# A hybrid attention and pooling block on eight cores: order of the work in the first stage, a weight fetch, table pieces and buffer names

## What was changed

The order of chunk 0's part is changed: the fourth piece of Wk is converted ahead of chunk 1's first two tiles, the square sum and scaling of chunk 2's first tiles move behind the last HT write of chunk 1 and behind K products, and two K blocks change places with work on chunk 1's tiles. The load of Wp leaves the constants (place 3 of the order) for the beginning of place 2. No table pieces are converted at place 6, the halo chunk; they continue at place 7 and end one place later. Each half of a V tile (`Vs`) and each block of K (`KTs`, `KMs`) gets a name of its own for the scheduler, and the stores read all of the names.

```diff
-        def evac(eng, dst, src, reads, writes):
+        def evac(eng, dst, src, reads, writes, over=()):
             if eng == 'vector':
-                S.op('vector', lambda e: e.tensor_copy(dst(), src()), reads=reads, writes=writes)
+                S.op('vector', lambda e: e.tensor_copy(dst(), src()), reads=reads, writes=writes, over=over)
             else:
-                S.op('scalar', lambda e: e.copy(dst(), src()), reads=reads, writes=writes)
+                S.op('scalar', lambda e: e.copy(dst(), src()), reads=reads, writes=writes, over=over)
...
-                    S.op('gpsimd', lambda e: e.dma_start(out=Wp[:], in_=w_pool_v), writes=['Wp'], dma='wp')
...
                         if ci < NCH:
-                            evac(ev1(), lambda kdst=kdst: kdst(0, 8), lambda ksrc=ksrc: ksrc(8), [PS(pb)], [('KTs', hs)])
+                            evac(ev1(), lambda kdst=kdst: kdst(0, 8), lambda ksrc=ksrc: ksrc(8), [PS(pb)], [('KTs', hs, fc)])
...
-                         reads=[('KTs', hs)], writes=[('kT_d', ci)], dma=('sK', hs))
+                         reads=[('KTs', hs, fc) for fc in range(KC)], writes=[('kT_d', ci)], dma=('sK', hs))
...
                         evac(ev1(), lambda vs=vs, cg=cg: Vs[vs][:, cg * 8:(cg + 1) * 8, 0:64],
-                             lambda pb=pb: banks[pb][:, :].rearrange('p (a b) -> p a b', a=8), [PS(pb)], [('Vs', vs)])
+                             lambda pb=pb: banks[pb][:, :].rearrange('p (a b) -> p a b', a=8), [PS(pb)], [('Vs', vs, cg)], over=[('Vs', vs)])
...
-                             reads=[('Vs', vs)], writes=[('v_d', t)], dma=('sV', vs))
+                             reads=[('Vs', vs), ('Vs', vs, 0), ('Vs', vs, 1)], writes=[('v_d', t)], dma=('sV', vs))
...
@@ -702,36 +701,36 @@
                 p1_wcast(1)
                 p1_K(0, [0, 1])
                 p1_wcast(2)
+                p1_wcast(3)
+                p1_K(0, [2, 3])
                 p1_front(1, 0)
-                p1_K(0, [2, 3])
-                p1_wcast(3)
                 p1_front(1, 1)
                 p1_K(0, [4, 5])
                 p1_T(1, 0)
-                p1_K(0, [6])
                 p1_HTevac(1, 0)
                 p1_front(1, 2)
+                p1_K(0, [6])
                 p1_T(1, 1)
-                p1_K(0, [7])
                 p1_HTevac(1, 1)
                 p1_front(1, 3)
-                p1_wcast(4)
+                p1_K(0, [7])
+                p1_keep(0)
                 p1_T(1, 2)
                 p1_HTevac(1, 2)
-                p1_keep(0)
-                p1_sum(2, 0)
+                p1_wcast(4)
                 p1_wcast(5)
                 p1_VU(0, 0, (0,))
                 p1_T(1, 3)
-                p1_scale(2, 0)
                 p1_HTevac(1, 3)
                 for j in range(1, 4):
                     p1_VU(0, j, (0,))
-                p1_sum(2, 1)
+                p1_sum(2, 0)
                 p1_K(1, [0, 1])
+                p1_scale(2, 0)
                 p1_wcast(6)
                 p1_wcast(7)
                 p1_K(1, [2, 3])
+                p1_sum(2, 1)
                 for j in range(4):
                     p1_VU(0, j, (1,))
...
@@ -743,6 +742,8 @@
                     nxt = order[idx + 1] if idx + 1 < len(order) else None
                     ntn = chunks[nxt][1] if nxt is not None else 0
                     p1_keep(ci)
+                    if idx == 2:
+                        S.op('gpsimd', lambda e: e.dma_start(out=Wp[:], in_=w_pool_v), writes=['Wp'], dma='wp')
                     if idx == 3:
                         p1_consts()
                     if idx == 7:
@@ -758,7 +759,7 @@
                             p1_HTevac(nxt, j)
                         if idx > 1 or j > 1:
                             p1_K(ci, [2 * j, 2 * j + 1])
-                        if idx >= 2 and j % 2 == 1 and tpi < len(pieces):
+                        if idx >= 2 and idx != 6 and j % 2 == 1 and tpi < len(pieces):
                             p1_table(tpi); p1_table(tpi + 1)
```

More of the change, by code:

```diff
@@ L599, in p1_K @@
                         if ci < NCH:
-                            evac(ev1(), lambda kdst=kdst: kdst(0, 8), lambda ksrc=ksrc: ksrc(8), [PS(pb)], [('KTs', hs)])
+                            evac(ev1(), lambda kdst=kdst: kdst(0, 8), lambda ksrc=ksrc: ksrc(8), [PS(pb)], [('KTs', hs, fc)])
                         else:
-                            evac('scalar' if fc % 2 else 'vector', lambda kdst=kdst: kdst(0, 4), lambda ksrc=ksrc: ksrc(4), [PS(pb)], [('KTs', hs)])
-                            evac('scalar' if fc % 2 else 'vector', lambda kdst=kdst: kdst(4, 4), lambda ksrc=ksrc: ksrc(4), [PS(pb)], [('KTs', hs)])
-                            evac('scalar' if fc % 2 else 'vector', lambda fc=fc: KMs[:, fc, :], lambda pb=pb: banks[pb][:, 256:384], [PS(pb)], ['KMs'])
+                            evac('scalar' if fc % 2 else 'vector', lambda kdst=kdst: kdst(0, 4), lambda ksrc=ksrc: ksrc(4), [PS(pb)], [('KTs', hs, fc)])
+                            evac('scalar' if fc % 2 else 'vector', lambda kdst=kdst: kdst(4, 4), lambda ksrc=ksrc: ksrc(4), [PS(pb)], [('KTs', hs, fc)])
+                            evac('scalar' if fc % 2 else 'vector', lambda fc=fc: KMs[:, fc, :], lambda pb=pb: banks[pb][:, 256:384], [PS(pb)], [('KMs', fc)])
                     if fcs[-1] < KC - 1:
@@ L607, in p1_K @@
                     S.op('gpsimd', lambda e, hs=hs, ci=ci: e.dma_start(out=kT_d[ci], in_=KTs[hs][:]),
-                         reads=[('KTs', hs)], writes=[('kT_d', ci)], dma=('sK', hs))
+                         reads=[('KTs', hs, fc) for fc in range(KC)], writes=[('kT_d', ci)], dma=('sK', hs))
                     if ci == NCH:
-                        S.op('gpsimd', lambda e: e.dma_start(out=km_d, in_=KMs[:]), reads=['KMs'], writes=['km_d'], dma='sKM')
+                        S.op('gpsimd', lambda e: e.dma_start(out=km_d, in_=KMs[:]), reads=[('KMs', fc) for fc in range(KC)], writes=['km_d'], dma='sKM')
                 vslot = {}
@@ L642, in p1_VU @@
                                 out=VH[vh][:], in0=vsrc(), scalar1=flg[:, f:f + 1], scalar2=None, op0=ALU.mult),
-                                 reads=[('Vs', vs), 'flg'], writes=[('VH', vh)])
+                                 reads=[('Vs', vs), ('Vs', vs, 0), ('Vs', vs, 1), 'flg'], writes=[('VH', vh)])
                             for hh in range(2):
```

## The computation

```python
h = rms_norm(x, norm_g)
u, g_pool, q, k, v, g_na = jnp.split(h @ w_in, splits, axis=-1)
pool_out = pool_mixer(u, w_pool, pool_scale) * jax.nn.silu(g_pool)
# pool_mixer: windows of 2, 4, 8, 16 tokens, mean minus the token, then w_pool per channel group, then pool_scale
na_out = neighborhood_attention(q, k, v, rpb, meta_bias) * jax.nn.silu(g_na)
# each token attends to 8 rows x 16 columns around it and to the 16 meta tokens,
# softmax(q k / 8 + bias) v, 16 heads of 64
y = rms_norm(x + jnp.concatenate([pool_out, na_out], axis=-1) @ w_out, final_g)
```

## Where the time went without the edit

| | before |
|---|---|
| time, median of 3 runs | 1762.98 us (1759.71 to 1766.43) |
| profiled execution, time | 1759.94 us |
| profiled execution, span of the slowest core (core 1) | 1758.4 us |
| spans of the eight cores | 1739.4 to 1758.4 us |
| granted clock of TensorE, mean by core | 0.984 to 0.992 |
| TensorE busy | 1690.5 us (96%) |
| VectorE busy | 998.7 us (57%) |
| ScalarE busy | 821.0 us (47%) |

### Profiler output for the unedited kernel

The page is one execution under the profiler, slowest core; times in us unless marked ns, Lnnn a source line. Parts: engine busy times, 40 slices in busy tenths (PEclk is TensorE's granted clock), DMA queues, the critical chain, the costliest instruction groups (busy, mean ns, idle before and its releaser), DMA issues.

```text
span 1758.4 us, 39342 instructions; the slowest of 8 cores (1739.4 to 1758.4 us)
## 1 busy us (share of the span) xinstructions
PE 1690.5 (96%) x13896; PEld 874.5 (50%) x13896; DVE 998.7 (57%) x1907; ACT 821.0 (47%) x1219; POOL 124.6 (7%) x202
## 2 busy tenths in 40 slices
PE   8898999999999999999999998999999999999998
PEld 3344544444455555655666654444444444444443
DVE  4344443442466675766777765555665566556654
ACT  4355656331256765677777762332333233323332
POOL 0012021111100000000000020000000000000000
PEclk9899999999999999999999999999999999999999
DMA  9689668673555566566533469634464345524421
GB/s 273 206 237 294 216 208 266 184 193 123 165 155 135 164 168 187 152 182 175 146 122 98 129 211 275 186 105 118 127 173 143 94 124 162 165 83 137 138 96 61
DMA packets 163814, 289.21 MB, mean 164 GB/s; under 512 B 70627, under 2 KB 92643, under 8 KB 155047
## 3 DMA queue, kind: packets, MB, share of 16 engines
q1 hardware_dynamic: 110167, 155.04, 30.6%
q0 software_dynamic: 37184, 95.66, 18.8%
q10 hardware_dynamic: 16272, 35.99, 6.6%
HBM read 194.90 MB, written 100.90 MB: 168 GB/s over the span
## 4 chain that ended last, share of the span: by engine, by line
PE 77%; DMA 6%; issue 5%; ACT 4%; DVE 4%; SPq 2%; ACTq 1%; POOL 0%; DVEq 0%; POOLq 0%
PE bankpair L433 19%; PE bankpair L949 9%; PE bankpair L407 9%; PE bankpair L380 9%; PE bankpair L593 7%; PE bankpair L625 7%; PE bankpair L926 6%; PE bankpair L1061 4%; PE bankpair L1030 3%; ACT sb_PT L1036 2%; DMA sb_Wp<-w_pool 2%; SPq L479 2%; DMA at_s<-sb_ATT 1%; PE bankpair L1049 1%; DVE sb_PT L1042 1%
## 5 line engine op out<-in xcount | busy, mean ns | idle before, releaser
L1036 ACT ACTIVATE sb_PT<-bankpair 128x1024 bf16<-128x1024 f32 (+1 forms) x368 | 318.9, 921 | 152.4 <-PE bankpair L1030 112.1
L433 PE MATMUL bankpair<-sb_Wo,sb_MIX 128*128 128x512 bf16 x1536 | 337.0, 381 | 3.0 <-DVE sb_MIX L417 3.0
L433 PEld LDWEIGHTS bankpair<-sb_Wo,sb_MIX 128*128 128x128 bf16 x1536 | 151.0, 98 | 187.1 <-issue 8.6
L1042 DVE TENSOR_TENSOR sb_PT<-sb_PT,sb_FT 128x1024 bf16<-128x1024 bf16 (+1 forms) x264 | 174.7, 667 | 107.5 <-ACT sb_PT L1036 104.8
L949 PE MATMUL bankpair<-sb_Wz,sb_HT 128*128 128x512 bf16 x768 | 195.2, 382 | 3.1 <-ACT sb_PM L979 2.7
L926 PE MATMUL bankpair<-sb_HT,sb_Wq 128*128 128x512 bf16 x768 | 196.1, 384 | 2.1 <-DVE sb_QT L217 2.0
L593 PE MATMUL bankpair<-sb_HT,sb_Wk 128*128 128x512 bf16 (+1 forms) x832 | 192.2, 386 | 4.8 <-DVE sb_HT L580 3.7
L625 PE MATMUL bankpair<-sb_Wv,sb_HT 128*128 128x512 bf16 x816 | 186.7, 383 | 2.7 <-DVE sb_Wv L217 2.7
L380 PE MATMUL bankpair<-sb_HT,sb_Wg 128*128 128x512 bf16 x768 | 181.5, 379 | 0.0
L441 ACT ACTIVATE sb_junk<-sb_Y 128x1024 bf16<-128x1024 f32 x48 | 50.7, 1057 | 266.5 <-DVE sb_Y L436 266.5
L407 PE MATMUL bankpair<-sb_HT,sb_Wg 128*128 128x512 bf16 x768 | 167.7, 379 | 0.0
(11 more groups left out here) (104 smaller groups left out, 1758.4 us busy)
## 6 DMA issues: line engine op xcount, KB each, us to landing
sb_X<-xall SPq DMA_DIRECT2D x51, 512.0 KB, 6.4
sb_XR<-xall SPq DMA_DIRECT2D x48, 512.0 KB, 3.8
y<-sb_O POOLq DMA_DIRECT2D x48, 512.0 KB, 2.9
sb_HT<-hT_s SPq DMA_DIRECT2D x23, 1024.0 KB, 7.7
sb_KR<-kT_s SPq DMA_DIRECT2D x14, 1024.0 KB, 7.1
sb_UW<-u_s SPq DMA_DIRECT2D x54, 256.0 KB, 9.5
kT_s<-sb_KTs POOLq DMA_DIRECT2D x13, 1024.0 KB, 9.3
v_s<-sb_Vs POOLq DMA_DIRECT2D x49, 260.0 KB, 3.9
```

Source lines behind the costliest of these rows:

```text
L433: S.op('tensor', lambda e, po=po, kc=kc, cg=cg, j=j: e.matmul(banks[po][:, :], MIX[:, kc, j * 128:(j + 1) * 128], Wo[kc // 4][:, kc % 4, c ...
L1036: S.op('scalar', lambda e: e.activation(out=PT[ps][0:nk, bi, :, 0:n].rearrange('p (a b) q -> p a b q', a=2), in_=bank2[sp][0:nk, :].rearra ...
L1042: S.op('vector', lambda e: e.tensor_tensor(out=PT[ps][0:nk, bi, :, 0:n], in0=PT[ps][0:nk, bi, :, 0:n], in1=bl['E'](hs), op=ALU.mult), read ...
```

## Forecast, written ahead of the run

TensorE, 96% busy, was taken to bound the kernel almost everywhere, so only its first-stage waits and lowered clock could be won. The terms 3.7 + 3 + 4.8 + 6 + 5 = 22.5 us gave 1,740 us, range 1,730 to 1,755.

## On the chip

The edit saved 1.1% of the run time.

| | before | after |
|---|---|---|
| time, median of 5 runs | 1759.71 us | 1738.26 us |
| profiled execution, time | 1759.94 us | 1737.08 us |
| span of the slowest core | 1758.4 us (core 1) | 1735.5 us (core 6) |
| spans of the eight cores | 1739.4 to 1758.4 us | 1720.1 to 1735.5 us |
| granted clock, mean by core | 0.984 to 0.992 | 0.992 to 0.996 |

The ratio of after to before is 0.9892, with a 95% interval of 0.9861 to 0.9924: 1.1% faster, some 19 us. Executions in which the cores of one die were granted a lower clock are left out of every ratio here, and in the trace of one experiment (Wp alone) the four cores of such a die are left out of the means.

What follows compares the result with a forecast made beforehand.

Steps and rivals of the forecast that it cites:

- 8 for the clock: First stage: time regained from the lowered clock, 3 us in chunk 0's part and 5 us over the later 160 us.
- chunk 1's K product waits for the last HT write: Chunk 0's part: the write goes ahead of scaling chunk 2's first tile; 3.7 us of wait, 3 us of clock.
- The fold's wait of 4.8 us for the pooling weights: At the fold: Wp, fetched a chunk earlier and ahead of the folding matrix, should be there; 4.8 us.
- The halo chunk: table pieces on ScalarE hold up its square sums: Transposes wait 7.1 us for HT writes, nearly all in and after the halo chunk; without pieces there, 6 us won.
- The names remove waits that TensorE does not feel: Separate keys for halves and blocks remove waits between evacuations that TensorE does not feel; nothing gained.
- The sum, 22.5 us: Whole forecast gain: 3.7 + 3 + 4.8 + 6 + 5 us.
- The way to the other side: Converted weights ahead of chunk 1's tiles wait for late loads, moved pieces stall ScalarE again: 1,772 us; chance of slower 0.04.

Runs made afterwards that it cites:

- Wp alone: The kernel before with only the load of Wp moved to the beginning of place 2; ratio to before 0.9944 (0.9909 to 0.9978).

## Afterwards

### Why the prediction was right, and where its steps were wrong

The forecast was 1,740 us with a range of 1,730 to 1,755; the kernel took 1,738.26 us (1759.71 before), a ratio of 0.9892. The main cause of the gain is that TensorE no longer waits in three places of the first stage, nor runs at a lowered clock behind them: from chunk 0's first K product to the start of the second stage (the first matmul of Q) the cores take 19.7 us less in the mean (6.6 up to the first transpose of chunk 2, 4.8 from there to the fold, 8.4 from the fold to Q), of some 19 to 21 us in the time. Of the 19.7 us, 12.8 are waits, where the forecast had 14.5, and 6.9 are time in which TensorE runs the same matmuls, where it had 8 for the clock; the granted clock rose from 0.89 to 0.97 between 20 and 80 us and from 0.975 to 1.00 between 160 and 320 us. No change can be read from the rest of the kernel (1315.9 us before, 1313.2 after, 1308 to 1321 from core to core), as the forecast had it.

*In chunk 0's part, chunk 1's K product waits for the last HT write, which stands behind a late tile. Forecast 3.7 us and 3 us of clock. The mechanism was right; that the size came out, 6.6 us in the mean, is in part luck.* The load of that tile still takes 18.8 us, and ScalarE still stands 6.15 us for it, but K now runs in that time (32 matmuls in 7.07 us instead of 9.66 us, directly behind V). K's wait, 3.3 us in the mean, is gone, but 2.1 us of it have come back at V's second half, whose weights both engines convert behind the late tile. Half of the 6.6 us, 3.3, was gained ahead of the first V product, in waits for scaled tiles and in the clock behind them. The forecast had left these waits out, as ending when X and Wv arrive; they did not all hang on the loads. With the new order alone this stretch took 22.2 us, against 25.0 to 25.5 in kernels with the old order run beside it, and the whole part up to the transpose 5.5 us less.

The other 2 to 3 us came with something that the forecast gave nothing, the names. Under one name for the whole of KTs, VectorE's K evacuation waited 5.42 us on one core for ScalarE's, which stood behind the late tile; VectorE then converted its piece of Wv late, 1.1 us after ScalarE's was ready. In the mean V's second half waits 2.7 us with the new order alone and 3.5 us in the changed kernel with the old names, against 2.1 us in the changed kernel, and V then takes 7.7 and 8.1 us up to the next transpose instead of 6.9. The load of the tile also lands at other times from trace to trace, so not all of the difference need be the names'. In the old order the names gave nothing here (54.5 us in the mean with them alone, 54.5 and 55.7 in kernels without them run beside it).

*The fold's wait of 4.8 us for the pooling weights. Right.* Fetched one chunk earlier, alone, it brought the fold's wait to zero, shortened the stretch up to it to 88.7 us, from 93.3 to 95.4 in the kernels run beside it, and the kernel to 0.9944 of its time. Wp landed in 12.6 us after its issue there instead of 33.7.

*The halo chunk: table pieces on ScalarE hold up its square sums, so they have to go. The place was right, the mechanism half.* The forecast had 6 us of waits and most of 6.4 us of clock for this and the fold; the stretch from the fold to Q is 8.4 us shorter, 4.7 of them waits. But ScalarE's lateness reached TensorE for the most part not through its square sums: VectorE, which writes HT, waited for ScalarE's evacuations into other halves and blocks of the same buffer, 24.2 us of them on core 1. Cutting either link is nearly enough. The waits for HT, 5.5 us before, fell to 1.9 us without pieces in the halo chunk, and to 1.8 us with the names alone, all pieces in place; so the way through the square sums, which the names leave open, is worth no more than these 1.8 us. From the fold to Q the kernel before took 264.8 us and the one with only the new order, run beside the two, 266.3; without the pieces it took 259.9, with the names alone 259.0, and with all parts 256.4. And with the pieces put back into the changed kernel it took 0.9869 of the time before, no more than the change itself.

*The names remove waits that TensorE does not feel: nothing. This step failed.* The names alone made the kernel 0.45% faster (0.9955, interval 0.9933 to 0.9978), about as much as each of the other parts (0.34 to 0.56%). The forecast looked at what each evacuation delays by itself, a bank that TensorE does not need yet, and not at what stands behind it in VectorE's queue: the HT write that the next transpose waits for. In the 5.42 us that VectorE's K evacuation waited with the new order alone, nothing else of VectorE ran, and what stood behind it followed at once. The Trainium skill, page "PSUM — Partial Sum Buffer", section "Engine vs sequencer instructions", says that the queues of ScalarE, VectorE and GpSimd are strictly first in, first out; the trace agrees.

*The sum, 22.5 us.* It came out near because two errors met: the three places were counted too high, and the names at nothing. With the names put back alone, the changed kernel reaches Q at 419.1 us in the mean, 13.9 us earlier than before (433.0); the names bring it to 413.5, 5.6 us more, of which 2.9 lie in chunk 0's part and 2.5 behind the fold. These are single traces, and the times do not settle it (0.9891 without the names, 0.9892 with them, intervals of 0.3 to 0.4% either way). The halo chunk's share was counted once but can be had in two ways: what leaving out the pieces does, the names do nearly as well, and with the names in place leaving out the pieces is worth 1.4 us from the fold to Q. That fits the times, though loosely: the four parts alone gain 0.34, 0.56, 0.39 and 0.45%, 1.74% in sum, each known to 0.2 to 0.35%, where all four together gain 1.08%.

*The way to the other side, a stall at converted weights whose loads are late.* It was there before and stays: V's first half waits 2.7 us for Wv before and 3.6 after, in the mean. No new stall of the table pieces was seen at the places behind the halo chunk, where the waits for HT come to 2.2 us or less on every core.

Open is which of the moves within chunk 0's part does how much of its 5.5 us; they were not run apart. The traces divide it: 3.1 us lie ahead of the first V product, and there only the fourth piece of Wk, K blocks, the first piece of Wv and a store moved; 2.4 us lie behind it, where the square sum and scaling of chunk 2's tile went behind the HT write. Open too is whether the new order alone is worth to the whole kernel what it gains at the head: in its trace the later waits were longer, and TensorE reached Q only 0.9 us earlier than before, while its time was 0.34% less.

### What to carry to other kernels

When two engines share the evacuations into one buffer, give each half or block its own name for the scheduler: under one name, in a scheduler that goes by names, each writer waits for the last one, the two queues go in step, and a delay of either (a late tile, a table load) reaches everything that stands behind an evacuation on the other. When two parts of a change cut the same chain of waits, their gains don't add: look for the link that passes the delay on before its source is taken away. And a load that one product needs is put ahead of the constants that nobody needs yet: here it landed in 10.4 to 15.2 us ahead of them, and in 33.7 us behind them.

### What the runs showed of the hardware

How long a load took hung on what stood ahead of it more than on its size. DMA issues of core 1 before, between 60 and 300 us (size, us to landing):

```profile
sb_Wp<-w_pool POOLq DMA_DIRECT2D x1, 512.0 KB, 33.7
sb_inve<-inve POOLq DMA_DIRECT2D x2, 128.0 KB, 23.7
...
sb_flg<-flags POOLq DMA_DIRECT2D x1, 1.0 KB, 22.9
```

A load of 1 KB took 22.9 us beside one of 128 KB with 23.7 us. In after, on core 6, Wp ahead of the constants took 15.2 us, and that of 1 KB then took 27.4 us, which no engine waited for (on core 1 it was 10.4 and 26.2 us):

```profile
sb_Wp<-w_pool POOLq DMA_DIRECT2D x1, 512.0 KB, 15.2
...
sb_flg<-flags POOLq DMA_DIRECT2D x1, 1.0 KB, 27.4
```
